# Where the last six retention pairs stand among the gate units

### Which function is being tuned?

```python
def even_mixer(h, s0, w_in, ret_decay_exp, gmlp_ws, gmlp_b, w_out):
    ...
    o, s_fin = bidir_retention(qf, kf, vf, log_gamma, s0.astype(jnp.float32))
    o = o * lax.rsqrt(jnp.mean(o * o, axis=-1, keepdims=True) + EPS)
    ret_out = (jax.nn.silu(g.astype(jnp.float32)) * o.reshape(b, L, RET_V_W)).astype(h.dtype)
    ...
    out = jnp.concatenate([ret_out, gm_out], axis=-1) @ w_out
    return out, s_fin.astype(h.dtype)
```

### What was edited?

The program order of the stage is changed on TensorE, ScalarE and VectorE. On TensorE gate units 0, 1 and 2 remain among the pairs and units 3 to 7 follow in a row. On ScalarE all roots precede the first tangent, and on VectorE all products of outputs precede the first gate. The banks of the gate units and of the four modulations are dealt anew.

```diff
         out_T(7)
         g_unit(0, between=6)
         final_state(10)
+        out_T(8)
+        out_stats(7)
         final_state(11)
-        out_T(8)
-        g_unit(1, between=7)
         out_T(9)
-        g_unit(2, between=8)
+        out_stats(8)
+        g_unit(1, between=9)
         out_T(10)
-        g_unit(3, between=9)
         out_T(11)
-        g_unit(4, between=10)
-        g_unit(5, between=11)
+        out_stats(10)
+        g_unit(2, between=11)
         readers[7] = [ac.at("rln", 11)]
-        for m in range(6, 8):
+        for m in range(3, 8):
             g_unit(m)
...
-        def g_out(m, between=None):
+        def g_out(m):
...
-                if between is not None and gi == 1:
-                    o_rms(between)

         o_square(7)
-        g_out(0, between=6)
+        o_rms(6)
         state_out(10)
+        o_square(8)
+        o_rms(7)
         state_out(11)
-        o_square(8)
-        g_out(1, between=7)
         o_square(9)
-        g_out(2, between=8)
+        o_rms(8)
         o_square(10)
-        g_out(3, between=9)
+        o_rms(9)
         o_square(11)
-        g_out(4, between=10)
-        g_out(5, between=11)
-        for m in range(6, 8):
+        o_rms(10)
+        o_rms(11)
+        for m in range(8):
             g_out(m)
...
-        def gate(m, between=None):
+        def gate(m):
...
-                if between is not None and gi == 1:
-                    o_out(between)
...
+        for j in range(6, 12):
+            o_out(j)
         for m in range(8):
-            gate(m, between=m + 6 if m < 6 else None)
+            gate(m)
...
-    for m, banks in enumerate(((1, 4), (0, 2), (1, 4), (0, 2), (1, 4), (0, 2), (6, 5), (1, 4))):
+    for m, banks in enumerate(((1, 4), (0, 2), (3, 5), (1, 4), (0, 2), (3, 5), (1, 4), (0, 2))):
         gbank[("g", m)] = banks
-    for m, b in zip(sorted(MODS_GATE), (3, 3, 3, 7)):
+    for m, b in zip(sorted(MODS_GATE), (6, 7, 6, 7)):
         gbank[("mod",) + MODS_GATE[m]] = (b,)
```

### What does the profiler show before the change?

The page is one execution under the profiler, slowest core; times in us unless marked ns, Lnnn a source line. Parts: engine busy times, 40 slices in busy tenths (PEclk is TensorE's granted clock), DMA queues, the critical chain, the costliest instruction groups (busy, mean ns, idle before and its releaser), DMA issues.

```text
span 668.9 us, 12281 instructions; the slowest of 8 cores (664.7 to 668.9 us)
## 1 busy us (share of the span) xinstructions
PE 625.7 (94%) x4207; PEld 373.8 (56%) x4207; DVE 369.6 (55%) x782; ACT 328.3 (49%) x575; POOL 45.2 (7%) x87
## 2 busy tenths in 40 slices
PE   0699999998789999999999999999999999999994
PEld 0255654565456656556665655666565656544584
DVE  0274543955554556666997114988857676312134
ACT  0746654568854478777121214333568777410011
POOL 1000001200010000000100000000000000000000
PEclk9988999999799999999999999999999999999998
DMA  8999998726699996696899999899984577650013
GB/s 232 155 168 207 225 181 144 152 88 121 139 155 173 172 166 112 106 163 110 128 166 173 169 175 171 148 158 171 170 141 84 107 122 131 104 86 1 0 56 135
DMA packets 18877, 93.04 MB, mean 139 GB/s; under 512 B 2432, under 2 KB 6912, under 8 KB 9216
## 3 DMA queue, kind: packets, MB, share of 16 engines
q0 software_dynamic: 11088, 78.78, 70.6%
q1 hardware_dynamic: 7728, 13.47, 6.3%
HBM read 164.73 MB, written 6.29 MB: 256 GB/s over the span
## 4 chain that ended last, share of the span: by engine, by line
PE 83%; DMA 7%; issue 3%; DVE 3%; ACT 3%; DVEq 0%; SPq 0%; POOL 0%; ACTq 0%; POOLq 0%
PE ps L718 53%; PE ps L377 15%; PE ps L900 12%; DMA ring<-l_w_mod 5%; DMA xT<-xin 2%; PE ps L457 1%; ACT L1125 1%; DVE bst L1417 1%; ACT gtmp L1147 1%; DVE xT L1654 0%; PE ps L395 0%; PE ps L453 0%; PE ps L575 0%; PE ps L475 0%; ACT sqo L1018 0%
## 5 line engine op out<-in xcount | busy, mean ns | idle before, releaser
L718 PE MATMUL ps<-hT,ring 128*128 128x512 bf16 (+1 forms) x1408 | 231.7, 326 | 0.5 <-DVE wbias L1585 0.3
L718 PEld LDWEIGHTS ps<-hT,ring 128*128 128x128 bf16 x1408 | 137.4, 98 | 90.5 <-issue 1.0
L1587 DVE TENSOR_TENSOR tq<-ps,rstd 128x256 f32<-128x256 f32 (+1 forms) x160 | 87.0, 555 | 60.8 <-ACT aT L1195 37.5
L1192 ACT ACTIVATE rl<-tq,wbias 128x256 f32<-128x256 f32 (+1 forms) x128 | 76.3, 606 | 27.3 <-DVE tq L1587 26.1
L718 PE MATMUL ps<-aT,ring 128*128 128x512 bf16 (+1 forms) x512 | 84.2, 326 | 0.0
L900 PE MATMUL ps<-aT,ring 128*128 128x512 bf16 (+1 forms) x512 | 83.9, 326 | 0.0
L1287 DVE SCALAR_TENSOR_TENSOR prod<-ring,scB 128x1024 bf16<-128x1024 bf16 x64 | 76.0, 1217 | 0.0
L1180 ACT ACTIVATE hT<-xT,Amod 128x256 bf16<-128x256 f32 (+1 forms) x48 | 26.8, 606 | 89.4 <-DVE xT L1551 89.4
L900 PEld LDWEIGHTS ps<-aT,ring 128*128 128x128 bf16 x512 | 50.1, 98 | 33.5
L718 PEld LDWEIGHTS ps<-aT,ring 128*128 128x128 bf16 x512 | 49.9, 98 | 32.3
L1551 DVE SCALAR_TENSOR_TENSOR xT<-ps,mod,xT 128x256 f32<-128x256 f32 (+1 forms) x48 | 28.6, 614 | 53.8 <-PE ps L718 53.8
(11 more groups left out here) (150 smaller groups left out, 657.9 us busy)
## 6 DMA issues: line engine op xcount, KB each, us to landing
ring<-l_ffn_w POOLq DMA_DIRECT2D x32, 1024.0 KB, 13.4
ring<-l_w_mod POOLq DMA_DIRECT2D x24, 1024.0 KB, 16.7
ring<-l_w_in POOLq DMA_DIRECT2D x14, 1024.0 KB, 19.1
xT<-xin SPq DMA_DIRECT2D x4, 768.0 KB, 9.7
ns<-Sfp SPq DMA_DIRECT2D x12, 256.0 KB, 3.2
ring<-l_w_out POOLq DMA_DIRECT2D x4, 768.0 KB, 9.4
xo<-xoth SPq DMA_DIRECT2D x2, 1024.0 KB, 19.1
ring<-l_w_out POOLq DMA_DIRECT2D x2, 1024.0 KB, 15.6
```

The source lines that it names most:

```text
L718: inst = pe.matmul(PS[b][:, 0:width], w[:, k, m * 128:(m + 1) * 128], rhs(k), start=(first and k == ks[0]), stop=(last and k == ks[-1]))
L1192: act.activation(rl[:, m % 2, a:b_], tq[m % 3][:, a:b_], AF.Relu, bias=wbias[2 * l][:, m, c:c + 1]).then_inc(*ac.up("relu", l, m, gi))
L1587: dve.tensor_tensor(out[:, a:b_], PS[b][:, 0:b_ - a], rstd[:, a:b_], OP.mult).then_inc(*ve.up(*sig, gi))
```

### How long did it take before?

| | us |
|---|---|
| median of 3 runs | 674.46 (674.04 to 675.09) |
| profiled execution, its time | 669.9 |
| profiled execution, span of the slowest core (5) | 668.9 |
| TensorE busy, whole span | 625.7 (94%) |
| the stage from 156.86 to 197.80 | 40.94 |
| in it TensorE / VectorE / ScalarE busy | 31.67 / 21.27 / 32.86 |
| in it mean granted clock of TensorE | 0.92 |

### What happened to the run time?

Run time went down by 0.8%.

| | before | after |
|---|---|---|
| median, us | 674.62 | 670.28 |
| ratio, 95% interval | | 0.992 (0.9892 to 0.9948) |
| profiled execution: time / span of the slowest core | 669.9 / 668.9 (core 5) | 667.33 / 666.3 (core 1) |
| first gate unit to output projection, that core | 40.94 | 35.51 |
| the same, median of the eight cores (least to most) | 40.9 (40.6 to 42.6) | 34.6 (34.5 to 35.5) |

The ratio is worth 5.4 us (3.5 to 7.3); it is further from 1 than the quotient of the medians, because it leaves out disturbed executions (in one of them, of 778.95 us, the four cores of one die had mean granted clocks of 0.82 to 0.83), which the median of after still holds.

A forecast was written before the change was run, and what follows sets the result against it. The prediction took ScalarE's table loads to hold up TensorE in the gating stage; 12 us of waiting or slow clock less 6 us of new waits gains 6 us, forecasting 668.5 us, range 665.8 to 671.8.

The forecast's parts named there:

- What bounds the stage: Gating stage: ScalarE, busy 32.9 of 40.9 us and alternating tangents with logarithms and exponentials, holds up TensorE; 13 table loads.
- TensorE's work of about 29 us: Gating stage: eight units at about 2.6 us, four modulations at 0.8, an estimated 5 us for remaining roots, outputs and states.
- 12 us of waiting or slow clock: Gating stage before the change: the part of its 40.9 us beyond TensorE's work of about 29 us.
- New waits of about 6 us: TensorE after the change: unit 3 1.5 us, unit 2 2.5, root sums of pairs 9 and 10 0.7 each, output projection 0.4.
- the likeliest case: Whole kernel: gating stage gains 6 us, giving 668.5 us; chance of being faster 0.90.
- Gain: 12 - 6 = 6 us: Gating stage: some 12 us of waiting or slow clock recovered, less about 6 us of new waits, gains 6 us.
- The strongest other way: Gating stage: waits before units 2 and 3 drop the clock, five units (13 us) run at half; near 680 us.
- The last wait of 1.6 us: Output projection: TensorE's 1.6 us wait mostly goes, because the projection's first bank no longer belongs to the last unit.
- The rest of the kernel keeps the gain: Feed-forward behind the gating stage: it showed no wait for weights, so it should keep the 6 us gain.

### Why the prediction came out, and which terms were off

The main cause is that 12 of the stage's 13 ScalarE table loads of 1.28 us are gone. They stood on the chain from one pair's root to the next, and TensorE waited for that chain. With 12 such loads put back into the changed kernel, by a tangent of 0.20 us ahead of each of the last six roots, it ran 10.5 us slower than the kernel before (ratio 1.0156). With the loads taken out of the old order, by exponentials in place of the gates' tangents, it ran 11.0 us faster (0.9837); one load behind the stage went with them, but the time behind the stage did not change. The change itself gives 5.4 us (0.992, interval 0.9892 to 0.9948) and 6.2 us in a second measurement (0.9907).

- **What bounds the stage: right.** ScalarE was said to hold TensorE up by turning between the tangents of the gates and the logarithms of the roots. ScalarE's busy time in the stage fell from 32.86 to 16.53 us and the stage from 40.94 to 35.51 us on the slowest cores. Most of that fall is the loads, 12 x 1.28 = 15.4 us; over the whole span ScalarE's busy time fell by 15.1 us (328.3 to 313.2).
- **TensorE's work of about 29 us, and 12 us of waiting or slow clock: right.** With no loads the old order took 31.1 us at a granted clock of 1.00, of which 2.0 us were waits: 29.1 us of work, 11.8 us less than the 40.9 us of before.
- **New waits of about 6 us: each in its place, most of them smaller.** The root sums of pairs 9 and 10 were put at 0.7 us each and waited 0.41 and 0.84; unit 2, which takes pair 10's bank, 2.5 and 2.09; unit 3, which takes unit 0's, 1.5 and 1.34; the output projection 0.4 and 0.43. The sum is 5.1 us on the slowest core, the 0.43 us of it behind the stage's end.
- **The slow clock left out of the likeliest case: this step failed.** The step "Gain: 12 - 6 = 6 us" took only the new waits off the 12 us of waiting and slow clock, and so gave the slow stretch of before back whole. After the change the clock still fell behind unit 2's wait, on five of the eight cores. On two of them unit 2's first half already took 1.87 us, against 1.03 on a core that kept the clock, and the stages are 35.5 and 34.5 us; on the other three unit 3's wait took up the loss. That 1 us and the 0.9 us by which the waits had been set too high nearly cancel, which is luck: 40.9 - 6 is about 35 us, measured were 34.5 to 35.5.
- **The strongest other way, the waits before units 2 and 3 dropping the clock so that the five units in a row run at half of it, and 680 us: did not come.** From unit 3 on each unit took 2.76 us, as a unit at the full clock took before. Longer waits went with more of the slow clock: with the loads put back, TensorE waited up to 3.8 us for roots and 4.8 us for unit 2's bank, the unit behind its last wait took 4.34 us, and the mean clock over the stage was 0.80, against 0.95.
- **The last wait of 1.6 us, ahead of the output projection, mostly goes: right.** It became 0.43 us. It was named among what TensorE pays for the loads, and there it does not belong: in the old order without loads it was still 1.6 us. With only the banks of the last two units exchanged in the kernel before, the wait was gone and the time fell by 2.1 us (0.9968, interval 0.9956 to 0.9979).
- **The rest of the kernel keeps the gain: right for waits, open for the clock.** No wait for weights came up behind. In the first profile of the changed kernel the cores were granted 0.81 near 480 us, for about 15 us on one die and 6 to 8 on the other, and the part behind the stage was 3 us longer (474.2 for 471.1 on the slowest cores); in the second profile of the same kernel it was absent. What brings it on was not tried.

The Trainium skill's page "ScalarE: Activation LUTs", section "Table sets: the hidden batching unit", advises to batch activations by table set instead of by function. This case agrees: batching the last six roots ahead of the tangents of all eight units took 12 loads out, and the time fell by 5.4 us. The same page of the Trainium skill, in "What ACT_TABLE_LOAD costs", puts a switch at 1283 ns for the load and about 2.66 us with a drain. The load agrees to the nanosecond; the drain does not show: where the loads were put back, two of them and a tangent of 0.20 us took 2.79 us together, and the measurement decides.

The 6 us of new waits already said that the new order costs part of the gain; the runs show what the old order would give without loads. It needs 31.1 us, the new order with its one load 34.6 (median of the cores). In the new one unit 2 waits 2.09 us for pair 10's product, and unit 3 waits 1.34 us for unit 0's gate, which stands behind the last root, the load that is left (1.28 us) and a tangent. The change pays because it trades 12 loads for such waits.

### What carries over to other kernels?

When two engines alternate unit by unit, count the table loads between the functions that the alternation mixes, and see whether the waits they cause land on the engine that sets the end; batch the functions by table even if that order makes new waits, after summing those waits by name. Swapping in a function of the neighbour's table, whatever it computes, shows in one run what the stage would take in its order without loads (here 31.1 us); count which loads go elsewhere with it (here one). A bank that the next stage claims first should not belong to the last unit of this one: here that was a wait of 1.6 us, for exchanging two pairs of numbers.

### What did the runs show of the hardware that was not expected?

Nearly equal waits can leave different clocks. Behind the same 0.84 and 2.09 us of waiting, one core of the changed kernel kept 2.4 GHz (granted 1.00, 1.03 us for eight matmuls) and another fell to 1.2 GHz (granted 0.50, 1.87 us); their stages differ by 1 us. Where the clock fell later, in the second half of the unit, the next wait was shorter by about as much as the unit was longer, and the stage lost at most 0.3 us.

In one profile of six, the first of the change, the granted clock stood at 0.81, between the two levels of 1.2 and 2.4 GHz, on all eight cores from about 63 and again from about 479 us on, the second time with TensorE busy without a gap. Each time it lasted some 15 us on the cores of one die and 4 to 8 on the other; that other die had it again from 241 us for 4 to 5 us, and two of its cores three times more (at 411, 453 and 507 us, 4 to 5 us each). The Trainium skill's page "TensorE: Matmul & The Clock Gate", section "Seeing it yourself", tells of a current limiter that takes a whole die to 13/16 of the clock; the level agrees, and so does, for the stretches at 63, 241 and 479 us, that the cores of a die go together. The Trainium skill has it hold while the load lasts, and in this profile the clock returned to 1.00 under the same load.
